# ScalarE's program order at three places around a two-stream diffusion block

## What was changed

ScalarE's program is reordered at three places. At the start of `context_and_latents` one tile's split stands ahead of the squares and roots of `rms()`, and three instead of four behind them. After the second differential attention one more split stands between the two roots, for the tile three past the first of the FFN. In `gated`, when something stands between the steps, the splits that followed the fourth gate-up now follow `between()`; for the first FFN `to_at(first=True)` no longer calls `ahead()` before its four copies. No instruction is added or removed.

```diff
--- before.py
+++ after.py
@@ -1473,7 +1473,7 @@
             def hi_of(dst, src):
                 nc.scalar.activation(dst, src, ACT.Copy).then_inc(hi_evac, 1)
 
-            def to_at(affine=None, at=0):
+            def to_at(affine=None, at=0, first=False):
 
 
                 for t in range(NT):
@@ -1498,7 +1498,11 @@
                             act.wait_ge(aff_ready, c.get("aff"))
                             hi_of(dst, PBf[:, 2 * t * 512:(2 * t + 1) * 512].rearrange("p (k t) -> p k t", k=4))
                         else:
-                            full()
+                            if first:
+                                c.add("full")
+                                act.wait_ge(wb_full, c.get("full"))
+                            else:
+                                full()
                             hi_of(dst, bank().rearrange("p (k t) -> p k t", k=4))
 
             def plain(n):
@@ -1525,9 +1529,14 @@
                     gu()
                     c.add("tile")
                     ahead(3)
-                step()
                 if between is not None:
+                    gu()
+                    gu()
+                    c.add("tile")
                     between()
+                    ahead(3)
+                else:
+                    step()
                 with act.Fori(0, loops) as i:
                     c.enter(i)
                     before = c.get("split")
@@ -1717,15 +1726,18 @@
                 c.add("o", 4)
                 for t in range(NT):
                     root(hs[:, 1, 0:8])
+                    if path and t == 0:
+                        ahead(RING + 1)
 
             def context_and_latents():
 
                 act.dma_start(TAB[:, 0:256].rearrange("p (t c) -> p t c", t=NT),
                               A["c_ax64"].rearrange("(t p) c -> p t c", p=P)).then_inc(tab_landed, 16)
+                tiles(1)
                 rms()
                 prm()
                 c.add("y", 2)
-                tiles(4)
+                tiles(3)
                 heads_t(4, 0, 0, False)
                 to_at(shifts(0, 0, 0))
                 plain(1)
@@ -1761,7 +1773,7 @@
                     act.wait_ge(wb_freed, c.get("wb"))
                     prm()
 
-                gated(F_FFN // P, to_at, late, lambda: to_at(shifts(0, 0, 1)))
+                gated(F_FFN // P, lambda: to_at(first=True), late, lambda: to_at(shifts(0, 0, 1)))
                 c.add("y", 4)
                 rms(XC)
                 gated(F_FFN // P, context_rows)
```

## The program it belongs to

```python
def second_block(x, c, ctx, c_ctx, ...):
    xc = ctx
    for i in range(2):
        h  = modulate(rmsnorm(x,  norm1_g[i]), sh1, sc1)
        hc = modulate(rmsnorm(xc, norm1_g[i]), csh1, csc1)
        y, yc = diff_attention(h, hc, ...)         # i == 0; grouped-query attention at i == 1
        x = x + g1 * y
        x = x + g2 * swiglu(modulate(rmsnorm(x, norm2_g[i]), sh2, sc2), ffn_w_gu[i], ffn_w_down[i])
        if i == 0:
            xc = xc + cg1 * yc
            xc = xc + cg2 * swiglu(modulate(rmsnorm(xc, norm2_g[i]), csh2, csc2), ffn_w_gu[i], ffn_w_down[i])
    return x

def rmsnorm(x, g):
    return x * rsqrt(mean(x * x, axis=-1) + 1e-6) * g

def swiglu(t, w_gu, w_down):
    gate, up = split(t @ w_gu, 2)
    return (silu(gate) * up) @ w_down
```

## The kernel as it stood

| | before |
|---|---|
| median of 3 runs | 2187.9 us |
| span of the profiled execution | 2187.5 us |
| TensorE busy (matmuls) | 1962.1 us, 90% |
| GpSimd busy | 1008.6 us, 46% |
| VectorE busy | 746.8 us, 34% |
| ScalarE busy | 737.2 us, 34% |
| splits by ScalarE, L1426 | 195 of 1908 ns |
| pieces by GpSimd, L644 | 780 of 1327 ns, four to a tile |

### Profiler output for the unedited kernel

How to read it: one execution, slowest core, us unless ns; L and a number is a source line. 1 busy time by engine, 2 the same in 40 slices (tenths; PEclk the granted TensorE clock), 3 DMA queues, 4 the chain that set the end, 5 groups by cost and what they waited for, 6 DMA issues and landing times. The chain is left out here.

```text
span 2187.5 us, 29236 instructions
## 1 busy us (share of the span) xinstructions
PE 1962.1 (90%) x11525; PEld 1488.9 (68%) x11525; DVE 746.8 (34%) x1336; ACT 737.2 (34%) x1026; POOL 1008.6 (46%) x784
## 2 busy tenths in 40 slices
PE   7879888999789997999887898999999997887998
PEld 5556654555367774554476686789988997767997
DVE  3453232111433133111244777821163214533112
ACT  3332320011233231111134545544364444444342
POOL 6326500000345630000174284088888886516886
PEclk9979998999899998999997998999999999998999
DMA  7535668999857649999953153056565665304662
GB/s 260 191 115 199 235 253 340 409 409 409 301 205 251 237 169 382 409 409 409 367 167 116 58 184 96 1 155 190 181 181 174 181 190 169 116 10 135 183 185 95
DMA packets 294981, 477.02 MB, mean 218 GB/s; under 512 B 16762, under 2 KB 196973, under 8 KB 294733
## 3 DMA queue, kind: packets, MB, share of 16 engines
q1 hardware_dynamic: 288812, 459.82, 59.5%
q10 hardware_dynamic: 6048, 15.53, 2.0%
HBM read 474.15 MB, written 1.15 MB: 217 GB/s over the span
## 5 line engine op out<-in xcount | busy, mean ns | idle before, releaser
L644 POOL TENSOR_TENSOR w_lo<-raw,w_hi 128x512 fp32r<-128x512 f32 x780 | 1008.4, 1327 | 1162.4 <-ACT w_hi L1426 1162.4
L710 PE MATMUL PS<-at_hi,w_hi 128*128 128x256 f32 x1680 | 488.4, 291 | 20.8 <-DVE at_lo L1935 16.9
L1426 ACT ACTIVATE w_hi<-raw 128x2048 fp32r<-128x2048 f32 x195 | 371.7, 1908 | 344.2 <-PE PS L712 335.8
L711 PE MATMUL PS<-at_lo,w_hi 128*128 128x256 f32 x1680 | 481.2, 286 | 0.0
L712 PE MATMUL PS<-at_hi,w_lo 128*128 128x256 f32 x1680 | 481.1, 286 | 0.0
L710 PEld LDWEIGHTS PS<-at_hi,w_hi 128*128 128x128 f32 x1680 | 328.7, 196 | 35.4 <-DVE at_lo L1935 16.3
L711 PEld LDWEIGHTS PS<-at_lo,w_hi 128*128 128x128 f32 x1680 | 328.7, 196 | 3.7 <-issue 2.6
L712 PEld LDWEIGHTS PS<-at_hi,w_lo 128*128 128x128 f32 x1680 | 328.3, 195 | 0.0
L710 PE MATMUL PS<-w_hi,at_hi 128*128 128x512 f32 (+1 forms) x480 | 192.6, 401 | 31.3 <-DVE at_lo L1935 13.7
L711 PE MATMUL PS<-w_lo,at_hi 128*128 128x512 f32 (+1 forms) x480 | 187.8, 391 | 0.0
L712 PE MATMUL PS<-w_hi,at_lo 128*128 128x512 f32 (+1 forms) x480 | 187.6, 391 | 0.0
(11 more groups left out here) (312 smaller groups left out, 2499.9 us busy)
## 6 DMA issues: line engine op xcount, KB each, us to landing
raw<-ffn_w_gu SPq DMA_DIRECT2D x132, 512.0 KB, 5.0
raw<-ada_w SPq DMA_DIRECT2D x64, 768.0 KB, 5.3
raw<-ffn_w_down SPq DMA_DIRECT2D x66, 512.0 KB, 4.1
raw<-l_e_up SPq DMA_DIRECT2D x48, 512.0 KB, 15.1
raw<-diff_w_in SPq DMA_DIRECT2D x48, 512.0 KB, 4.6
raw<-l_xkv SPq DMA_DIRECT2D x32, 512.0 KB, 5.6
w_plain_hi<-l_e_gate SPq DMA_DIRECT2D x32, 512.0 KB, 15.0
w_plain_lo<-l_e_gate SPq DMA_DIRECT2D x32, 512.0 KB, 15.3
```

What stands on the lines that cost most here:

```text
L644: ins = nc.gpsimd.tensor_tensor(w_lo[:, n % RING, part], raw[:, order_of(n) % RAW, part], w_hi[:, n % RING, part].bitcast(F32), ALU.subtract)
L710: pe.matmul(dst, s_hi, m_hi, start=first, stop=False)
L711: pe.matmul(dst, s_hi, m_lo, start=False, stop=False)
L1426: nc.scalar.activation(w_hi[:, n % RING, :], raw[:, s % RAW, :], ACT.Copy).then_inc(hi_done, 1)
```

## Timing with the edit

About level: a run takes 0.44% less time than it did.

The changed kernel took 2180.16 us (median of 6 runs, 2174.57 to 2182.27), against 2187.38 us for the kernel before (6 runs, 2186.63 to 2191.44). The ratio is 0.9956, with a 95% interval of 0.9943 to 0.997: about 9.6 us faster by the ratio, between 6.6 and 12.5. A second set, on another occasion, gave 2180.42 us and 0.9957 (0.9938 to 0.9975). The gain is real and smaller than the 14 us forecast, which lies outside the interval; the time itself lies at the slow end of the forecast's range of 2170 to 2181 us.

A forecast was written before the change was run, and what follows sets the result against it. Where the change acts, the prediction took TensorE to wait for weight tiles that ScalarE split late. Gains of 8.2 + 6.3 - 0.4 = 14.1 us gave 2174 us, 8 times in 10 between 2170 and 2181.

The forecast's parts named there:

- The first place: At the stage's start, an earlier split removes TensorE's wait and the low clock behind it: 5.8 + 2.7 - 0.3 = 8.2 us.
- idle time 5.8: At the stage's start, TensorE's standstill of 5.82 us until 1114.14 goes, as the weight tile is ready in time.
- low clock 2.7: Behind the stage-start wait, 16 matmuls in 5 us against 24, over about 5.9 us, cost some 2.7 us.
- 0.3 for the next tile: The next stage-start tile, still split at 1107.15, is ready near 1114.1, about 0.3 us after it is wanted.
- Between the two places: In the stretches that follow, TensorE is busy throughout, so none of the 14.1 us has slack to fall into.
- The second place: At the FFN's fourth tile, a split between the roots, near 1412, removes wait and low clock: 3.4 + 2.9 = 6.3 us.
- idle time 3.4: TensorE's wait of 3.42 us for the FFN's fourth tile goes, since the tile is ready long before 1423.6.
- low clock 2.9: The FFN's fourth tile, taking 8.4 us until 1435.45, takes about 5.5 us at full clock, saving 2.9 us.
- The third place: At the FFN's copies, gate-up starts about 1.1 us earlier, but TensorE waits about 1.5 us for the tile after: -0.4 us.
- The rival named: Splits held behind the copies leave GpSimd a tile behind; waits and low clock take back 14 us; no separate chance given.

## Looking back

### Why the direction was right and the gain forecast too large

The forecast was 2174 us, 14.1 us faster than 2187.9, with a range of 2170 to 2181. The kernel took 2180.16 us against 2187.38, ratio 0.9956 (0.9943 to 0.997), so about 9.6 us faster by the ratio and 7.2 by the medians. The direction held, the time lies just inside the range, and the gain was forecast too large.

**The main cause.** The kernel is faster because TensorE no longer waits for two weight tiles that ScalarE split late: 5.82 us at the start of the stage and 3.42 us in the first FFN. Both waits are absent from the trace of the changed kernel. With the first split alone moved the kernel took 2184.22 us (ratio 0.9983, 0.9969 to 0.9996), with the second alone 2181.02 us (0.9974, 0.9959 to 0.999), with both 2176.81 us (0.9952, 0.9936 to 0.9968). In the traces the stretch of the first is 6.3 to 6.7 us shorter in every kernel that has it, and that of the second 4.3 us in the two kernels that have it between the two roots and leave the third place as it was.

**The first place (one tile's split ahead of the squares and roots), forecast at 8.2 us.** The terms were idle time 5.8, low clock 2.7, less 0.3 for the next tile. From the second of the four values tiles on, the sum was right: 22.2 us against 30.2, so 8.0. Its terms were not. The rows read for the low clock, 16 matmuls in 5 us against 24, give 2.0 us over 5.9 us and not 2.7, and the trace has 2.1 (the fourth tile took 7.6 us against 5.5); and the next tile cost nothing where 0.3 us was taken off. That the sum came out is in part luck. What was not forecast lies ahead of it: the first of the four tiles started 0.5 us later, as it also did in the two kernels without the early split, and took 8.0 us against 7.2, as 5.2 us of it ran at a granted 0.50 and only 3.4 us in the kernel before. Counted from the end of the experts, 6.6 us are left. All five profiled runs with the early split have 4.9 to 5.9 us of low clock in this tile, and the three without it 3.1 to 3.4, although no instruction up to there is changed; why is open.

**Between the two places, where the forecast kept every gain in full** because TensorE is busy there. That left out the clock. In this stretch the five kernels with the early split lose 0.3 to 2.0 us, and the two others gain 0.1 and 0.4. In the profiled run after the change 2.8 us are lost in one product near 1232 and 2.2 us come back near 1365:

```profile
1225.00:1230.00 5.00, 2.90 (x17) 2.42 (x16) 2.92 (x11) 2.65 (x8) 0.00 (x0) 0.77 0.02 3
1230.00:1235.00 5.00, 3.96 (x12) 3.08 (x11) 3.51 (x6) 1.12 (x2) 0.00 (x0) 0.50 0.00 0
1235.00:1240.00 5.00, 5.00 (x17) 3.93 (x16) 4.86 (x5) 0.00 (x0) 0.00 (x0) 0.70 0.00 0
```

The columns are the window, its length, the busy time of TensorE, its weight loads, VectorE, ScalarE and GpSimd, the granted clock, and DMA. The kernel before had 0.89 and 1.00 in the last two windows, with 18 and 23 matmuls in place of 12 and 17. The work there is the same, and only the point at which the full clock comes back differs; that it moves because of the change is not shown.

**The second place (one more split between the two roots), forecast at 6.3 us.** The terms were idle time 3.4 and low clock 2.9. The wait went, and the fourth FFN tile took 5.8 us and not 8.2, so the low clock was worth 2.4; the forecast had counted the tile up to 1435.45, where ScalarE starts on its result, and set it against 5.5 us at full clock. TensorE came to the end of this tile 6.0 us earlier. Then it waited 1.46 us for the next, the down tile, and 4.3 us were left. This is the step that failed: the forecast checked that the early split disturbed nothing on ScalarE, and did not ask what GpSimd, set to work 7.5 us sooner, would disturb. GpSimd's four pieces took 6.10 us instead of 5.0 beside VectorE's head norm, VectorE's operations took up to 2.20 us instead of 1.23, the second root came 6.8 us behind the first and not 5.8, the first tile's gating came 2.4 us later, and the split for the down tile stands behind it. With the same split one root later, where VectorE's chain is nearly through, the roots were 5.8 us apart, VectorE's operations took 1.23 us, the split for the down tile came 1.2 us earlier, and the wait for that tile was gone.

The Trainium skill, SBUF — State Buffer, section Who interferes with whom, says that VectorE instructions with two SBUF inputs and GpSimd instructions that read SBUF take turns on a shared port, and that the one that comes second waits. The trace agrees: the products of VectorE's head norm took 1.73 and 2.20 us instead of 1.23 where GpSimd's early pieces ran, and 1.23 us where they did not.

**The third place (splits behind the copies), forecast at -0.4 us.** The copies started at once and the first gate-up 1.4 us earlier (forecast 1.1), and the second waited 1.44 us for GpSimd (forecast 1.5). Net, the trace shows 0.2 us lost. This step held. With one of the two held splits put ahead of the copies again, the kernel took 2175.76 us (0.9948, 0.9928 to 0.9968), and the stretch was 1.6 us shorter.

**The rival named,** GpSimd a tile behind throughout the FFN and 2190 us, did not happen: after these two waits TensorE does not wait for GpSimd again in this FFN.

**The sum.** In the two profiled runs of the changed kernel 6.6 us at the first place, less 1.3 to 2.0 behind it, and 4.0 at the other two give about 8.5 to 9.3 us. The ratios of 0.9956 and 0.9957 say 9.6 and 9.4, and the interval of the first holds this sum. It leaves out the work behind these places, -3.3 us in one of the two runs and +0.2 in the other, which was not explained.

### What to carry to other kernels

When work is moved earlier on one engine, follow it to the engine that it releases, and look for what that engine shares with a third: the split moved here was free on ScalarE, and 1.6 us of its gain went in a wait for the next tile, most of it through GpSimd and VectorE. Of several deferred pieces, hold back only those that nobody wants next; putting one split of two back ahead of the copies made the stretch 1.6 us shorter. And where the clock falls after waits, count a removed wait at its own length and take the clock's share as uncertain.

### What the runs showed that was not expected

- The clock's share of a wait is not fixed. Behind the same wait of 3.4 us the FFN's fourth tile took 8.2 us in the kernel before (0.56 and 0.75 granted in the windows from 1425 and 1430) and 5.8 us in the kernel with the first split alone moved, whose matmuls up to there are the same. So 2.4 us of the gain at the second place can be had or missed with the wait still there.
- A VectorE operation on 128x8 elements took 1.15 us beside GpSimd and 0.17 us without it, so here a small operation took nearly as long as one of GpSimd's pieces of 1.3 us. The Trainium skill, SBUF — State Buffer, section Who interferes with whom, names tensor_scalar among the operations that can take the shared pair of ports; the row fits that.
- The 1084 us of work ahead of the first change, the same in all kernels, ended between 3.1 us earlier and 5.6 us later than in the kernel before. So a difference of 5 us between two profiled runs has to be placed in a stretch before it says anything of the change.
